# A collected redesign of a transformer-block kernel: on-chip reciprocal-root row, deeper weight rings, side jobs, finer feed-forward order, and own tokens loaded ahead of the first value weights

## The chip, the cores and the metric

One Trainium2 chip, all 8 cores. Every core runs the same program on its own inputs and there is no traffic between cores. The metric is the time in microseconds (us) of the slowest core, as the device reports it. Each core has a matrix engine (PE, with its weight loads PEld), a vector engine (DVE), a scalar engine (ACT), a general engine (POOL), and a queue engine (SP) that issues nearly all transfers from device memory. All of them run side by side and meet only at semaphores.

## The reference

One layer over 1024 tokens of 1024 channels, in float32:

```python
h = rmsnorm(x, norm1_g)
c_a, c_g, p_in, q, k, v = split(h @ w_in)        # 256, 256, 256, 512, 512, 512 columns
y_conv = (silu(layernorm(causal_dwconv31(c_a * sigmoid(c_g))))) @ pw_w + pw_b
y_pool = (trailing mean over 2/4/8/16 tokens - token) @ pool_w * pool_scale
# stick-breaking attention, 8 heads of 64: A[t,s] = sigmoid(z_ts) * prod_{s<j<t} (1 - sigmoid(z_tj)), s < t
x = x + concat(y_conv, y_pool, A @ v) @ w_out
val, gate = split(rmsnorm(x, norm2_g) @ ffn_up)  # 2816 columns each
x = x + (val * gelu(causal_dwconv3(gate))) @ ffn_down
out = rmsnorm(x, final_g)
```

## The kernel before, in words

Each core owns 128 tokens, computes keys and values for all 1024 tokens up to and including its own (padded with zero rows in front), and everything else for its 128 tokens with a small halo. The engines' programs are written by hand, one block for each engine, so the order of work on an engine is the order of its code. Products that need more than one pass are done as three matmuls with rounded high and low parts (`three`, L460; `key_product`, L466): ACT rounds the high part, DVE or POOL subtracts to get the low part.

The stages, in the order of PE:

- **Keys** (L466): 8 row tiles of weights (`w_raw`, a ring of 3 slots) and 16 half tiles of x^T (`x_raw`, a ring of 6). First half of the tokens for all k, then the second half, 192 matmuls. Eight row blocks of x (`xn`, a ring of 2) go to ACT for the sums of squares (L764).
- **The reciprocal root** (L979 to L982): its columns on 128 partitions have to become a row that all partitions see. It is written to device memory as `rstd_scratch` (L316) and read back by a broadcast as `rstd_row`. DVE then scales the eight key banks into `kT` (L999), ACT and POOL round them into `k_hi` and `k_lo` (L784, L397).
- **Own projections** (L501): ten column tiles `own_w` (ring of 6) against the own tokens `xog`. DVE takes them out (L1025). The matmuls of a tile wait for the key bank that they overwrite.
- **Values and attention**: eight value jobs V0 to V7 (24 matmuls each), scores of four head pairs (L531), sigmoids on ACT (L809, L810), a scan and a product on DVE (`stick`, L1051, L1053), transposes back on PE (L557), convolution taps on DVE in between (L1015). Scores of the first pair wait for `q_lo`, made by POOL (L399).
- **Mix**: weighted values AV0 to AV3 (L598), pointwise convolution (L580), pool maps (L572), then the output projection (L643), 8 rows of `wout`.
- **Feed-forward**: six groups of four (the last of two) channel tiles: gate products (L664), value products and down products (L460), transposes (L695), taps on DVE (L1105 to L1115), low parts of the down weights on DVE (L1124, three of four) and on POOL (L449, one of four).
- **End**: squares of the two output halves (L950), the root, and two outputs from SP (L373).

SP's queue is one list too. Relevant here: the own weights and value weights are issued behind the return of the row (L316 and what follows it); `xo`, the own tokens for the residual, is issued after the last weighted values; `val_raw` group 0 after the last transposes; `wout` after V7.

Of the kernel before, what the change touches and what calls it, by code (L numbers as in the profile page):

```python
# [11 lines left out]

# [27 lines left out]
DOWN_V = 3  # L40
# [13 lines left out]
for _name, _n in (("conv_w", 2 * CONV_K), ("conv_b", 2), ("ln_g", 2), ("ln_b", 2),  # L54
# [9 lines left out]
WARM_STEPS = 9  # L64
W_SLOTS = 3
X_SLOTS = 6
HT = TT // 2

JOBS = ["V0", "V1", "V2", "V3", "V4", "V5", "LN_SUM", "V6", "LN_VAR", "V7", "AV0", "PW0", "AV1",
        "PW1", "AV2", "POOL0", "AV3", "POOL1"]  # L70
JOB = {name: n for n, name in enumerate(JOBS)}
JOB_BANK0 = 4

MIX_JOB = ["PW0", "PW1", "POOL0", "POOL1", "AV0", "AV1", "AV2", "AV3"]
MIX_ORDER = (4, 0, 5, 1, 6, 2, 7, 3)
# [6 lines left out]
def build(nc, io):  # L82
    out = io["out"]
    rstd_dram = nc.dram_tensor("rstd_scratch", [1, S], F32).ap()

    with ExitStack() as ctx:
# [29 lines left out]
        rstd = sb(ctx, "rstd", [P, TT])  # L116
        var2 = sb(ctx, "var2", [P, EXT])
# [13 lines left out]
        pool_bd = sb(ctx, "pool_bd", [P, 2, P])  # L131
        sig = sb(ctx, "sig", [P, 2, TAIL])
        conv_u = sb(ctx, "conv_u", [P, 2, TAIL])
        acc = sb(ctx, "acc", [P, 2, 2, EXT])
        ln_sq = sb(ctx, "ln_sq", [P, 2, EXT])
        ln_root = sb(ctx, "ln_root", [P, EXT])
        ln_rstd = sb(ctx, "ln_rstd", [P, EXT])
        pool_in = sb(ctx, "pool_in", [P, 2, PTAIL])
        win_a = sb(ctx, "win_a", [P, 2, PTAIL])
# [20 lines left out]
        with ExitStack() as w:  # L160
            kT = sb(w, "kT", [P, PAIRS, S])
            with ExitStack() as w2:
                own_w = sb(w2, "own_w", [P, OWN_SLOTS, KT, P])
            take = sb(w, "take", [P, 4, S])
            keep = sb(w, "keep", [P, 2, S])
        val_raw = sb(ctx, "val_raw", [P, 2, KT, BANK])
        down_raw_a = sb(ctx, "down_raw_a", [P, 2, D])
        with ExitStack() as w:
            x_raw = sb(w, "x_raw", [P, X_SLOTS, BANK])
            xn = sb(w, "xn", [P, 2, D])  # L170
# [4 lines left out]
        with ExitStack() as w:  # L175
# [4 lines left out]
            xo = sb(w, "xo", [P, KT, EXT])  # L180
# [4 lines left out]
        w_raw = sb(ctx, "w_raw", [P, W_SLOTS, D_ATTN])  # L185
# [4 lines left out]
            squared var_ready root_ready rstd_ready ones_set own_scaled own_ready own_read sig_done u_done halo_set conv_ready  # L190
# [4 lines left out]
            valT_ready inner_done inner_high inner_low down_high down_low_v down_low_p down_done  # L195
            y_ready fin_squared y_gained fin_var fin_root fin_rstd act_step dve_step pool_step""".split()
        s = {n: sem(n) for n in names}
        job_read = [sem(f"job_read{b}") for b in range(2)]
        y_done = [sem(f"y_done{h}") for h in range(2)]
        dma = {}  # L200
        for name, slots in (("vecs", 1), ("consts", 1), ("gains", 1), ("small", 2), ("x", X_SLOTS),
                            ("w", W_SLOTS), ("xn", 2), ("xog", 1), ("own", OWN_SLOTS), ("wout", KT),
                            ("gate", TT), ("val", 2), ("down", 4), ("xo", 1), ("fg", 1), ("rstd_out", 1), ("rstd_row", 1), ("y", 2)):
# [21 lines left out]

        def wait_job_read(eng, name):
# [11 lines left out]

        def wait_down_low(eng, f):

            g, n = divmod(f, GRP)
            if n < DOWN_V:
                eng.wait_ge(s["down_low_v"], DOWN_V * g + n + 1)
            else:
                eng.wait_ge(s["down_low_p"], (GRP - DOWN_V) * g + n - DOWN_V + 1)

        def key_bank(b):

            h, c = divmod(b, PAIRS)
            return c, slice(h * BANK, (h + 1) * BANK)  # L250

# [20 lines left out]
        def _(sp):  # L272
# [3 lines left out]
            def load_weights(k):  # L276

                if k >= W_SLOTS:
                    sp.wait_ge(s["w_low"], k - W_SLOTS + 1)
                load("w", k % W_SLOTS, w_raw[:, k % W_SLOTS, :], io["wk" if k < KT else "wv"][k % KT])  # L280

            def load_x(n):

                h, k = divmod(n, KT)
                if n >= X_SLOTS:
                    sp.wait_ge(s["x_low"], n - X_SLOTS + 1)
                load("x", n % X_SLOTS, x_raw[:, n % X_SLOTS, :], io["xT"][k][:, h * BANK:(h + 1) * BANK])

            def load_rows(t):

                if t >= 2:
                    sp.wait_ge(s["squared"], t - 1)
                load("xn", t % 2, xn[:, t % 2, :], io["xn"][t])
# [951 lines left out]
```

## Time and profile before

| | us |
|---|---|
| median of 3 timed runs | 326.03 (325.03 to 326.69) |
| span of the profiled execution, slowest core (core 0) | 307.1 |
| median minus span: what lies around the span | 18.9 |
| spans of the other seven cores | 300.1 to 305.5 |
| PE busy in the span | 266.8 (87%) |
| DVE busy | 177.7 (58%) |
| ACT busy | 142.8 (46%) |
| POOL busy | 48.2 (16%) |
| DMA moved | 60.46 MB, mean 197 GB/s |

The profile lists no time of its own for the profiled execution apart from its spans, so the median stands beside the span here. A busy share is a mean over stages that have different limits, so the stages have to be looked at one by one. In the rows below a matmul of a 128x512 tile shows about 0.4 us from start to end, but the next one starts about 0.23 us later: they are pipelined.

### The profile page before, as it was taken

How to read it: one execution, taken by the hardware profiler on the slowest of the kernel's cores; microseconds unless marked ns; L12 is line 12 of the kernel's file. 1: busy time of each engine (PE TensorE's matmuls, PEld its weight loads, DVE VectorE, ACT ScalarE, POOL GpSimd, SP SyncE). 2: the span in 40 equal slices, each digit the busy share in tenths (PEclk: the TensorE clock that was granted, in tenths of full speed). 3: DMA queues.
4: the chain of work that ended last, by engine and by line, in shares of the span. 5: the costliest groups of instructions: out<-in, count | busy, mean ns of one | idle time of the engine just before them, and what ended most of it. 6: DMA issues, size and time to landing. Idle time of an engine off the chain costs nothing.

```text
span 307.1 us, 4177 instructions; the slowest of 8 cores (300.1 to 307.1 us)
## 1 busy us (share of the span) xinstructions
PE 266.8 (87%) x1652; PEld 231.0 (75%) x1652; DVE 177.7 (58%) x297; ACT 142.8 (46%) x223; POOL 48.2 (16%) x49
## 2 busy tenths in 40 slices
PE   5999999001998749999999999999999999999992
PEld 5888887001997537788788899989889898898981
DVE  0744401002462977999942023588979698797942
ACT  3645743001623105668556252468074481926732
POOL 0000000250930298000000000304003011030300
PEclk9799999655799978999999999999999999999998
DMA  6999969958968010212213999999999999952301
GB/s 117 279 178 310 279 152 250 22 24 211 323 183 261 2 68 2 83 54 68 70 68 102 279 337 317 342 368 307 332 351 321 340 308 338 330 183 107 139 0 68
DMA packets 20882, 60.46 MB, mean 197 GB/s; under 512 B 3072, under 2 KB 6528, under 8 KB 20224
## 3 DMA queue, kind: packets, MB, share of 16 engines
q1 hardware_dynamic: 20720, 60.20, 68.8%
q8 instruction: 13, 0.21, 0.3%
q14 instruction: 5, 0.04, 0.0%
q10 hardware_dynamic: 144, 0.01, 0.0%
HBM read 59.67 MB, written 0.53 MB: 196 GB/s over the span
## 4 chain that ended last, share of the span: by engine, by line
PE 62%; DMA 25%; DVE 3%; ACT 3%; issue 2%; SPq 2%; POOL 1%; DVEq 0%; ACTq 0%
PE psum L460 35%; PE psum L664 12%; DMA xn<-in_xn 8%; DMA w_raw<-in_wv 7%; DMA rstd_scratch<-rstd 6%; PE psum L643 4%; DMA x_raw<-in_xT 4%; PE psum L557 3%; PE psum L598 3%; PE psum L531 3%; SPq L274 2%; ACT xn L764 2%; DVE w_lo L965 1%; PE psum L695 1%; POOL xog L444 1%
## 5 line engine op out<-in xcount | busy, mean ns | idle before, releaser
L501 PE MATMUL psum<-xog,own_w 128*128 128x160 f32 (+2 forms) x160 | 22.5, 305 | 23.3 <-DVE kT L999 22.8
L664 PE MATMUL psum<-x1g,gate_w 128*128 128x130 f32 x352 | 40.8, 275 | 0.0
L501 PEld LDWEIGHTS psum<-xog,own_w 128*128 128x128 f32 x160 | 21.9, 204 | 24.1 <-issue 23.2
L664 PEld LDWEIGHTS psum<-x1g,gate_w 128*128 128x128 f32 x352 | 40.0, 191 | 0.0
L1078 DVE TENSOR_TENSOR val_lo<-val_raw,val_hi 128x1024 fp32r<-128x1024 f32 (+1 forms) x24 | 25.6, 1129 | 20.4 <-ACT val_hi L897 20.4
L460 PE MATMUL psum<-w_hi,x_hi 128*128 128x512 f32 x64 | 26.2, 410 | 2.4 <-DVE pool_in L1025 2.4
L466 PE MATMUL psum<-x_hi,w_hi 128*128 128x512 f32 x64 | 25.0, 400 | 2.6 <-ACT x_hi L759 2.6
L449 POOL TENSOR_TENSOR down_lo<-down_raw_b,down_hi 128x1024 fp32r<-128x1024 f32 x5 | 13.3, 2667 | 79.5 <-ACT down_hi L921 79.5
L466 PE MATMUL psum<-x_lo,w_hi 128*128 128x512 f32 x64 | 25.6, 400 | 0.0
L466 PE MATMUL psum<-x_hi,w_lo 128*128 128x512 f32 x64 | 25.5, 399 | 0.0
L460 PE MATMUL psum<-w_lo,x_hi 128*128 128x512 f32 x64 | 25.4, 397 | 0.0
L460 PE MATMUL psum<-w_hi,x_lo 128*128 128x512 f32 x64 | 25.4, 397 | 0.0
L965 DVE TENSOR_TENSOR w_lo<-w_raw,w_hi 128x512 fp32r<-128x512 f32 x16 | 12.7, 803 | 19.5 <-ACT w_hi L754 19.5
L1051 DVE TENSOR_TENSOR_SCAN keep<-keep 128x1024 f32<-128x1024 f32 (+1 forms) x9 | 20.3, 2253 | 3.7 <-ACT keep L810 3.7
L897 ACT ACTIVATE val_hi<-val_raw 128x1024 fp32r<-128x1024 f32 (+1 forms) x24 | 21.6, 975 | 0.0
L972 DVE SCALAR_TENSOR_TENSOR x_lo<-x_raw,gains,x_hi 128x512 fp32r<-128x512 f32 x16 | 11.8, 750 | 13.8 <-ACT x_hi L759 13.8
L999 DVE TENSOR_TENSOR kT<-psum,rstd_row 128x512 f32<-128x512 f32 x8 | 4.9, 680 | 23.8 <-DMA rstd_row<-rstd_scratch 23.8
L460 PE MATMUL psum<-val_hi,x_hi 128*128 128x512 f32 (+1 forms) x48 | 18.5, 386 | 0.0
L754 ACT ACTIVATE w_hi<-w_raw 128x512 fp32r<-128x512 f32 x16 | 10.1, 630 | 17.9 <-DMA w_raw<-in_wv 14.2
L460 PE MATMUL psum<-val_hi,x_lo 128*128 128x512 f32 (+1 forms) x48 | 18.1, 376 | 0.0
L460 PE MATMUL psum<-val_lo,x_hi 128*128 128x512 f32 (+1 forms) x48 | 18.1, 376 | 0.0
L1015 DVE SCALAR_TENSOR_TENSOR acc<-conv_u,vecs,acc 128x130 f32<-128x130 f32 x58 | 17.3, 366 | 0.0
(152 smaller groups left out, 530.0 us busy)
## 6 DMA issues: line engine op xcount, KB each, us to landing
gate_w<-in_gate_w SPq DMA_DIRECT2D x22, 512.0 KB, 13.7
val_raw<-in_val_w SPq DMA_DIRECT2D x5, 2048.0 KB, 14.1
down_raw_a<-in_down_w SPq DMA_DIRECT2D x12, 512.0 KB, 9.2
own_w<-in_own_w SPq DMA_DIRECT2D x10, 512.0 KB, 8.3
down_raw_b<-in_down_w SPq DMA_DIRECT2D x10, 512.0 KB, 8.5
x_raw<-in_xT SPq DMA_DIRECT2D x16, 256.0 KB, 7.7
xn<-in_xn SPq DMA_DIRECT2D x8, 512.0 KB, 5.0
wout<-in_wout SPq DMA_DIRECT2D x8, 512.0 KB, 11.4
```

Of the source, the lines that this page charges most:

```text
L449: tt(down_part(1, f), quarters(down_raw[f % 4]), down_part(0, f).bitcast(F32), ALU.subtract).then_inc(s["down_low_p"], 1)
L460: ins = mm(dst, lhs[a], rhs[b], start=(first and n == 0), stop=(last and n == 2))
L466: return mm(bank[PAIRS * h + c].rearrange("p (t n) -> p t n", n=P), (w_hi, w_lo)[a][:, k, c * P:(c + 1) * P], (x_hi, x_lo)[b][:, HT * h:HT ...
L501: ins = mm(bank[j % 8][:, 0:TAIL - t0], own_w[:, j % OWN_SLOTS, k, :], xog[:, k, t0:], start=(k == 0), stop=(k == KT - 1))
L643: ins = mm(bank[j // 2][:, (j % 2) * 256:(j % 2) * 256 + EXT], wout[:, k, j * P:(j + 1) * P], mixT[:, k, :], start=(n == 0 and j % 2 == 0) ...
L664: ins = mm(bank[4 + m % 2][:, i * 256:i * 256 + EXT], gate_w[:, (f + i) % TT, k, :], x1g[:, k, :], start=(k == 0 and i == 0), stop=(k == K ...
L897: A(val_hi[:, k, 0:n], val_raw[:, g % 2, k, 0:n], ACT.Copy).then_inc(s["val_high"], 1)
L965: tt(w_lo[:, k % KT, :], w_raw[:, k % W_SLOTS, :], w_hi[:, k % KT, :].bitcast(F32), ALU.subtract).then_inc(s["w_low"], 1)
L972: stt(x_lo[:, tiles, k, :], x_raw[:, n % X_SLOTS, :].rearrange("p (t n) -> p t n", n=P), gains[:, 0, k:k + 1], x_hi[:, tiles, k, :].bitcas ...
L1015: ins = stt(total, rows, w, total, ALU.mult, ALU.add)
L1051: own.done(nc.vector.tensor_tensor_scan(back, back, back, 1.0, ALU.mult, ALU.bypass))
L1078: tt(val_lo[:, k, 0:n], val_raw[:, g % 2, k, 0:n], val_hi[:, k, 0:n].bitcast(F32), ALU.subtract).then_inc(s["val_low"], 1)
```

## The change

- **Start.** 14 warm-up steps on PE for 9. All eight key weight tiles have slots of their own (`wk_raw`), the eight `xn` blocks too, so those loads wait for nothing. The order of the x half tiles is 0, 8, 1, 2, ..., 7, 9, ..., 15 (`X_ORDER`). PE does the first k of the second half of the tokens for three banks early, and then the second half bank by bank. `xog` is no longer loaded; POOL makes it from `x_raw` as the tiles pass.
- **The row.** `rstd_scratch` and its two transfers are gone. The root is computed in two halves of four columns. For each half DVE makes diagonal matrices of its high and low part, PE multiplies ones with them (two matmuls of 512 columns), and DVE copies the bank into `rstd_row`. The second half's copy and its four key banks come after the low parts of five value weight tiles on DVE.
- **Weights.** The value weights' ring has 5 slots (3 plus two small tiles). SP issues own and value weights alternately once the eight low parts of the key weights are made.
- **Queries, taps.** `q_lo` moves from POOL to DVE. Convolution taps are spread as 6, 3, 3, 18, and then 5 behind each `stick` (before: 8, 27, then 4).
- **Side jobs.** The layer norm's sums and the pool maps leave the value jobs' two banks for banks 2 and 3. Transposes of odd heads go into the middle of a value job, those of the halo into the middle of V7.
- **Mix.** Order of the rows (2, 3, 4, 0, 5, 1, 6, 7), interleaved with the weighted values. The first two rows' weights are loaded early into a free half of `v_nat`.
- **Own tokens.** `xo` shares memory with the ring of the value weights and is loaded ahead of value weights group 0.
- **Feed-forward.** Gate pairs, value chunks and down tiles are ordered one by one. POOL makes no low parts. The last two down tiles are loaded into gate slots. The residual's transposes use the transpose form.
- **End.** Root straight from the two sums, two DVE steps fewer, the first output half issued by ACT.

The core of the diff:

```diff
-WARM_STEPS = 9
-W_SLOTS = 3
+WARM_STEPS = 14
+W_RING = 3
+W_SLOTS = W_RING + 2
+X_ORDER = [0, KT] + [n for n in range(2 * KT) if n not in (0, KT)]
+EARLY_BANKS = 3
-MIX_ORDER = (4, 0, 5, 1, 6, 2, 7, 3)
+MIX_ORDER = (2, 3, 4, 0, 5, 1, 6, 7)
...
@@ SP @@
-            sp.wait_ge(s["rstd_ready"], 1)
-                sp.dma_start(rstd_dram.rearrange("o (t p) -> p (o t)", p=P), rstd[:]).then_inc(dma["rstd_out"][0], 16)
-            load_own(1)
-            sp.wait_ge(dma["rstd_out"][0], 16)
-            load("rstd_row", 0, rstd_row[:], rstd_dram.to_broadcast((P, S)))
+            sp.wait_ge(s["w_low"], KT)
+            for j in range(W_SLOTS):
                 load_own(j)
+                load_weights(KT + j)
+            load_own(OWN_SLOTS - 1)
+            for k in range(KT + W_SLOTS, 2 * KT):
                 load_weights(k)
+            for j in range(OWN_SLOTS, NOWN):
+                load_own(j)
...
             sp.wait_ge(s["tr_ready"], 2 * (HEADS + 1))
+            sp.wait_ge(s["w_low"], 2 * KT)
+            load("xo", 0, xo[:], io["xT"][:, :, S - EXT:].rearrange("k p t -> p k t"))
             load_val(0)
             sp.wait_ge(s["job_ready"], JOB["V7"] + 1)
-            for k in MIX_ORDER:
+            for k in MIX_ORDER[EARLY:]:
                 load("wout", k, wout[:, k, :], io["wout"][k])
             sp.wait_ge(s["job_ready"], JOB["AV3"] + 1)
-            load("xo", 0, xo[:], io["xT"][:, :, S - EXT:].rearrange("k p t -> p k t"))
...
@@ PE @@
+            def rstd_rows(h, b):
+                pe.wait_ge(s["diag_ready"], h + 1)
+                pe.wait_ge(s["ones_rounded"], 1)
+                for part in range(2):
+                    ins = mm(bank[b], ones_r[:], diag[:, part].rearrange("p t n -> p (t n)"), start=(part == 0),
+                             stop=(part == 1))
+                ins.then_inc(s["row_ready"], 1)
...
+                if j == ROW_OWN:
+                    pe.wait_ge(s["k_read"], ROW_BANK + 1)
+                    rstd_rows(1, ROW_BANK)
+                elif j == ROW_OWN + 1:
+                    pe.wait_ge(s["row_read"], 2)
...
@@ DVE @@
+            row_scale(0)
+            keys_out(0, 7)
+            row_scale(1)
+            for k in range(KT, KT + W_SLOTS):
+                w_low(k)
+            keys_out(1, ROW_BANK)
...
+            def keys_out(h, b):
+                dve.wait_ge(s["row_ready"], h + 1)
+                nc.vector.tensor_copy(rstd_row[:, h * BANK:(h + 1) * BANK], bank[b]).then_inc(s["row_read"], 1)
+                dve.wait_ge(s["row_read"], h + 1)
+                for n in range(PAIRS * h, PAIRS * (h + 1)):
+                    c, cols = key_bank(n)
+                    dve.wait_ge(s["k_ready"], n + 1)
+                    tt(kT[:, c, cols], bank[n], rstd_row[:, cols], ALU.mult).then_inc(s["k_read"], 1)
...
+            for g in range(NG - 2):
+                if g > 0:
+                    inner_out(g)
+                    inner_low(g)
+                for f in group_tiles(g):
+                    down_low(f)
...
+                gate_taps(2 * g + 2)
+                val_low(g + 2, (0, 1))
+                gate_taps(2 * g + 3)
+                val_low(g + 2, (2, 3))
```

## Rows read from the trace of the kernel before

**Rows 1.** Spans and granted clock of the cores.
```profile
core 0: 307.1 us, clock 0.941
```

**Rows 2.** The chain of waits of core 0: start us, us, what.
```profile
51.37 17.43 DMA rstd_scratch<-rstd
...
101.34 5.73 PE psum L460 x24
107.06 4.79 issue
...
123.62 5.54 PE psum L460 x24
...
130.03 1.60 PE psum L531 x12
...
131.85 0.88 PE psum L557 x8
...
180.83 12.97 PE psum L643 x116
...
227.48 1.78 PE psum L727 x16
```

**Rows 3.** Busy times by stage, core 0: us, engines (instructions), granted clock, DMA share, GB/s.
```profile
9.10:53.10 44.00, 43.99 (x189) 35.96 (x187) 16.33 (x27) 25.02 (x41) 0.00 (x0) 0.97 1.06 244
...
20.00:25.00 5.00, 5.00 (x23) 4.14 (x23) 2.10 (x3) 2.07 (x3) 0.00 (x0) 1.00 0.89 151
...
53.10:75.90 22.80, 0.00 (x0) 0.00 (x0) 0.81 (x2) 0.02 (x1) 5.80 (x9) 0.56 0.81 72
...
76.00:80.00 4.00, 4.00 (x16) 4.00 (x17) 3.97 (x7) 4.00 (x7) 3.41 (x3) 0.52 1.01 358
...
170.90:193.80 22.90, 22.90 (x259) 21.80 (x259) 4.63 (x4) 8.55 (x15) 0.00 (x0) 1.00 0.98 318
193.80:301.10 107.30, 107.21 (x682) 95.19 (x681) 86.84 (x141) 57.55 (x81) 15.69 (x9) 1.00 0.78 264
```

**Rows 4.** Who waited for whom, core 0: total us, times, longest us.
```profile
PE psum L501 <- DVE kT L999: 22.8, 1, 22.8
...
PE psum L460 <- DVE pool_in L1025: 2.4, 1, 2.4
```

**Rows 5.** The order of time, PE, the start and the own projections.
```profile
7.67 1.66 PE L466 MATMUL psum<-x_hi,w_hi 128*128 128x512 f32 x4 [2.60 <-ACT x_hi L759]
...
75.93 18.38 PE L501 MATMUL psum<-xog,own_w 128*128 128x160 f32 x128 [22.84 <-DVE kT L999]
```

**Rows 6.** The order of time, DVE, one head of the attention.
```profile
126.91 2.28 DVE L1051 TENSOR_TENSOR_SCAN keep<-keep 128x1024 f32<-128x1024 f32 x1
129.23 1.23 DVE L1053 TENSOR_TENSOR take<-take,keep 128x1023 f32<-128x1023 f32 x1
130.37 1.15 DVE L1015 SCALAR_TENSOR_TENSOR acc<-conv_u,vecs,acc 128x130 f32<-128x130 f32 x4
```

**Rows 7.** Groups of instructions by line and shape: busy us, mean ns, idle before.
```profile
L965 DVE TENSOR_TENSOR w_lo<-w_raw,w_hi 128x512 fp32r<-128x512 f32 x16 | 12.7, 803 | 19.5 <-ACT w_hi L754 19.5
...
L754 ACT ACTIVATE w_hi<-w_raw 128x512 fp32r<-128x512 f32 x16 | 10.1, 630 | 17.9 <-DMA w_raw<-in_wv 14.2 <-DMA w_raw<-in_wk 2.3 <-DMA gains<-in_gains 1.3
...
L999 DVE TENSOR_TENSOR kT<-psum,rstd_row 128x512 f32<-128x512 f32 x8 | 4.9, 680 | 23.8 <-DMA rstd_row<-rstd_scratch 23.8
...
L399 POOL TENSOR_TENSOR q_lo<-q,q_hi 128x512 fp32r<-128x512 f32 x1 | 6.4, 6388 | 18.4 <-ACT q_hi L833 18.4
...
L449 POOL TENSOR_TENSOR down_lo<-down_raw_b,down_hi 128x1024 fp32r<-128x1024 f32 x5 | 13.3, 2667 | 79.5 <-ACT down_hi L921 79.5
...
L1124 DVE TENSOR_TENSOR down_lo<-down_raw_b,down_hi 128x1024 fp32r<-128x1024 f32 x5 | 12.6, 2514 | 0.0
...
L1124 DVE TENSOR_TENSOR val_lo<-down_raw_a,val_hi 128x1024 fp32r<-128x1024 f32 x2 | 2.4, 1214 | 0.0
```

**Rows 8.** The order of time, the end of the kernel.
```profile
303.91 0.82 SPq L373 DMA_DIRECT2D out<-fg  x2
```

More of the change, by code:

```diff
@@ L11 @@
 from contextlib import ExitStack
+from itertools import islice
 import concourse.bass as bass
@@ L39 @@
 NG = -(-FT // GRP)
-DOWN_V = 3
 FFN_K = 3
@@ L455, in _, with three @@
             mm = nc.tensor.matmul
-            def three(dst, lhs, rhs, first, last):
+            def three(dst, lhs, rhs, first, last, **check):
                 for n, (a, b) in enumerate(((0, 0), (0, 1), (1, 0))):
-                    ins = mm(dst, lhs[a], rhs[b], start=(first and n == 0), stop=(last and n == 2))
+                    ins = mm(dst, lhs[a], rhs[b], start=(first and n == 0), stop=(last and n == 2), **check)
                 return ins
@@ new lines, in _, with gate_pair @@
+            weighted_values(0)
+            pointwise(0)
+            weighted_values(1)
+            mix_rows(0)
+            pointwise(1)
+            weighted_values(2)
+            mix_rows(1)
+            mix_rows(2)
+            weighted_values(3)
+            for n in range(3, KT):
+                mix_rows(n)
+            def gate_pair(m):
+                f = 2 * m
+                if m >= 2:
+                    pe.wait_ge(s["gate_read"], m - 1)
+                for i in range(2):
+                    pe.wait_ge(dma["gate"][(f + i) % TT], 16 * ((f + i) // TT + 1))
+                for k in range(KT):
+                    if f == 0:
+                        pe.wait_ge(s["x1g_done"], k + 1)
+                    for i in range(2):
+                        ins = mm(bank[4 + m % 2][:, i * 256:i * 256 + EXT], gate_w[:, (f + i) % TT, k, :], x1g[:, k, :],
+                                 start=(k == 0 and i == 0), stop=(k == KT - 1), skip_group_check=True)
+                ins.then_inc(s["gate_ready"], 1)
+                if f == 0:
+                    pe.wait_ge(s["sum2_set"], 1)
+                    mm(bank[6][:, 0:EXT], ones[:], sum2[:], start=True, stop=True).then_inc(s["sum2_ready"], 1)
@@ L769, in _ @@
             act.wait_ge(dma["gains"][0], 16)
-            for n in range(2 * KT):
+            for n in X_ORDER:
                 if n < KT:
@@ L773, in _ @@
                 x_high(n)
-                if n >= KT and n % 2 == 1:
-                    squares((n - KT) // 2)
-            for t in range(KT // 2, TT):
-                squares(t)
-            act.wait_ge(s["var_ready"], 1)
-            A(root[:], var[:], ACT.Sqrt).then_inc(s["root_ready"], 1)
+            for h in range(2):
+                for t in range(HT * h, HT * (h + 1)):
+                    squares(t)
+                roots(h)
             warm_up(ACT.Sigmoid)
@@ L984, in _ @@
             dve.wait_ge(dma["gains"][0], 16)
-            for n in range(2 * KT):
+            for n in X_ORDER:
                 if n < KT:
@@ L1008, in taps @@
+            last_tap = {}
+            def taps(count):
+                for i, k in islice(tap_order, count):
                     rows, w, total = conv_u[:, i, k:k + EXT], vcol("conv_w", i * CONV_K + k), acc[:, i, k % 2, :]
```

652 lines of the change are left out of this document (385 added, 267 removed).

## The prediction, made before the kernel was changed

> **What bounds the kernel now.** First the spans: core 0 is the slowest with 307.1 us [rows 1], so the sum follows core 0. What lies around the span is 326.03 - 307.1 = 18.9 us, and I keep that constant. Then the chain of waits, in order of time, with the busy times by stage beside it. They show four different kernels in a row:
> - Keys, to 53.1 us: PE is busy 43.99 of 44.00 us and moves no faster if data comes earlier [rows 3].
> - From 53.10 to 75.90 PE does nothing [rows 3]. The chain names the write of the root's column to device memory, 17.43 us [rows 2], and the waits show PE's first own projection idle for 22.8 us behind the first scaled key bank [rows 4]. The clock was granted at 0.52 in the first 4 us after it, practically the lower level, 1.2 GHz [rows 3].
> - Own projections and value weights, 75.9 to 101.34, where the first value job starts [rows 2].
> - From 101.34 to the end PE carries the chain. One hole is left: 4.79 us ahead of the scores [rows 2], while POOL takes 6.388 us for `q_lo` [rows 7]. In the feed-forward stage PE is busy 107.21 of 107.30 us [rows 3]: only less PE work can shorten it.
>
> **Start and keys.** The count of key products stays 192. Two root rows add 4 matmuls of 512 columns; the stage's 44.00 us for x189 is 0.23 each [rows 3], so +0.9. Before, PE idled 2.60 us ahead of the first product [rows 5], and the stage's mean clock was 0.97, that is some 0.03 x 44 = 1.3 us of loss [rows 3]. Five more warm-up steps fill most of that hole: I take -1.2 (between 0 and -1.9). Keys end at 53.1 + 0.9 - 1.2 = 52.8. Is the first row in time? Its diagonals need four blocks of x. 8.6 MB come before it is whole (key weights 2.1, x halves 4.2, constants 0.2, four blocks 2.1), at 244 GB/s [rows 3] from 2 us on it is there at 37, and with a square, a root and eight small and two wide DVE steps the diagonals are ready at about 42.5. PE asks for them 8.6 us ahead of the keys' end, at 44.2. Margin 1.7, cost 0.
>
> **Own projections.** Eight tiles took 18.38 us [rows 5]; 4 us of it at half clock [rows 3] cost 2.0, so 16.4, and two more of the shortest kind 1.8 each: 20.0. One wait is new. The fourth own tile waits for the second root row, whose copy on DVE stands behind five low parts of value weights. Behind that copy wait the four key banks, with them the own tiles 4 to 7, and ACT's and POOL's `k_hi` and `k_lo`. Bytes ahead of the fifth value tile: 10.9 MB up to the small vectors (in at 46.7 by 244 GB/s), and 5 x 0.786 = 3.93 MB, for which I take the 318 GB/s of [rows 3]: 59.1, landed at 60.1. Then ACT's rounding 0.63, DVE's low part 0.70 and a copy 0.68 [rows 7], with handovers 62.3. PE is there after three tiles and a root row, 52.8 + 6.4 + 0.45 = 59.6. Stall 2.7, from 0 (rate of 358 GB/s as in 76 to 80 us [rows 3] and more) to 6.5 (244 GB/s throughout). Two idle stretches of nearly this length had different ends: that of 2.60 us ahead of the first product [rows 5] cost clock, that of 2.4 us ahead of V0 [rows 4] did not. I take half of 1.4: +0.7. The last own tile: 18.2 MB in all are in at 46.7 + 7.3/0.318 = 69.7, needed at 74. So V0 starts at 52.8 + 20.0 + 2.7 + 0.7 = 76.2 for 101.34: **-25.1**.
>
> **Values and attention.** From 101.34 to 123.62 are two value jobs and two scores [rows 2]. At full clock they are 5.54 and 130.03 to 131.85 = 1.82 each [rows 2]: 14.7. The rest, 22.28 - 14.7 = 7.6, is the 4.79 us hole and the low clock behind it. With `q_lo` on DVE (one pass like the low part, 0.70) right behind the last query bank, it is ready 2 to 3 us after V0's start, 5.5 are there: **-7.6**. The rest of the stage is PE work that stays. DVE is the cover. A head cost it 4.52 us (2.28 + 1.23 + 1.15 less overlap [rows 6]), and becomes 4.79 with the fifth tap, where PE takes (5.54 + 1.82 + 2 x 0.88)/2 = 4.56. Head 0 can start at V0 + 9.2; head 5 is ready at +36.7, and PE wants it in the middle of V5, at +41.9. Heads 6, 7 and the halo have margins of 6.4, 6.1 and 5.8. Without this cover each late microsecond would count fully.
>
> **Mix.** PE's work only changes places. The first row whose weights come after V7 is wanted 10.3 us behind V7's end. Issued from 3.6 us ahead of it: own tokens 0.53, value group 0 2.1, this row 0.52 MB, at 318 GB/s [rows 3] 9.9 us, so landed at +7.3. Moving the own tokens ahead makes group 0 1.7 us later; it lands at +5.7 and ACT wants it at +13.9. Cost 0, but 3 us of margin is all there is.
>
> **Feed-forward.** The transposes of the residual took 1.78 for 16 passes [rows 2], those of a head's half 0.88 for 8 with one pass each [rows 2]; eight in that form: **-0.9**. The new order must not uncover DVE or ACT. DVE was busy 86.84 us [rows 3] over 5.5 groups, 15.8 each; with the handovers to and from ACT that the new order puts between value chunks, taps and inner part I come to 17.7 a group, PE needs 18.7 (four down tiles, a value group, two gate pairs, a transposition), the first down tile of a group has its low part 2 to 3 us early, and the last group's inner low part is 0.6 us early. DVE gets five more low parts of 1.214 us, but loses what it lost to POOL: with POOL's own product at 2.667 us, DVE's beside it took 2.514 us instead of 1.214 [rows 7]. That is 5 x 1.3 = 6.5 saved for 6.1 added.
> Advanced Engine Details and Errata of the Trainium skill, VectorE Performance Modes, says that one of the two SBUF ports of VectorE is shared with GpSimd and that instructions of both block one another. The trace agrees. By that rule `k_lo` on POOL would also slow DVE's low parts of value weights; here most of these wait for data anyway.
>
> **End.** The outputs were issued by SP one behind the other, 0.82 us for both [rows 8]; on two queues one of 0.4 goes. Two DVE hops go, 0.2 each, with a handover: **-0.9** (0 to -1.2).
>
> **Sum**: -25.1 - 7.6 - 0.9 - 0.9 = -34.5; 326.0 - 34.5 = **291.5 us**.
>
> **Rivals.**
> - *Transfers bound the front.* For it: in the keys stage the engines were full at 244 GB/s, and at 151 GB/s from 20 to 25 us [rows 3]. Against it: 318 and 358 GB/s in other stretches. With 244 GB/s throughout the fifth value tile lands at 63.8, the last own tile at 46.7 + 29.9 + 1 = 77.6, and V0 starts at 79.4 to 81: +3 to +5, 295 to 296.5. Chance 0.20. DMA: Bandwidth & Descriptors of the Trainium skill, Bandwidth, gives each of two streaming cores about 358 GB/s; by that there would be no stall and 288.
> - *DVE bounds the feed-forward.* Its 17.7 of 18.7 us leave 1.0; a handover chain ACT, DVE, ACT for the inner part that is 2 us longer uncovers 1 us per group, five times: 296. For it: DVE was busy 86.84 of 107.3 [rows 3] and each order is now fixed tile by tile. Chance 0.10.
> - *It does not do what it says in the front.* The row still comes late (a second half behind five weight tiles) and POOL's hole returns as a DVE one: half the two large terms' gain beyond the round trip is lost, 300. Chance 0.03.
> - *Slower.* All front loads run at the rate of the 20 to 25 us stretch, since nothing throttles them now and eight cores ask at once: 18.2 MB at 151 GB/s are in at 122, V0 starts at 124, 48 us behind the forecast: 339. It decides from an average under 18.2 MB/109 us = 167 GB/s. Against it: 244 over the whole stage. Chance 0.02.
> - The forecast itself: 0.65, own range 288 to 294.
>
> **How the numbers follow.** The likeliest is 291.5. Low end: no stall, no clock loss and a full gain at start and end give 287.4. High end: transfers late and DVE late together give 300. Below 0.5% (1.6 us, what a measurement of this kernel can tell from none) on either side of 326 nothing but a large mishap leads: a third of the third rival's 0.03 goes to no change, the last rival's 0.02 to slower, so faster 0.97, same 0.01, slower 0.02.
>
> **What would show it.** PE's first own projection right behind the last key product with no gap; V0 at about 76 us, one wait of 2 to 3 us ahead of the fourth own tile, ended by a DVE copy of the row; no hole ahead of the first scores and full clock from there to the end; PE busy over 99% of the feed-forward stage, POOL without work there. The forecast is wrong if V0 starts after 80 us, if value jobs show gaps of waiting for `stick`, or if the feed-forward stage (from the last output-projection product to the last down product, 107.3 us) is not within 106 to 107.5.

## The result and the profile after

The changed kernel takes 275.01 us (median of 5 runs, 274.65 to 278.3); the kernel before, timed beside it, 326.4 (325.03 to 328.13). The ratio is 0.8444, with an interval of 0.8387 to 0.85. The forecast was 291.5 with a range of 287 to 300: the sign is right, the time lies 12 us below the range. The ratio did not repeat: on later occasions the kernel before took 310 to 315 us, and beside one of these (314.24) the kernel after took 277.82, ratio 0.881. The spans of the five executions at 325 to 328 are not on record; single executions of the same kernel on later occasions took as long (326.22, 327.19) when the cores of one die ran at a lower granted clock, and whether the five were of that kind can't be told.

The profiled execution took 278.3 us. Its spans, the slowest core and two others:

```profile
core 0: 276.5 us, clock 0.985
core 1: 267.9 us, clock 0.996
core 3: 267.2 us, clock 0.994
```

Two things are to be seen. The time is 1.8 us more than the slowest span, where the forecast had kept 18.9 us. And half of the cores (1, 3, 4 and 6) need 267 to 268 us, the others 271 to 276.5. In the run that gave the median the slowest span was 273.2.

The chain of waits of core 0 after (start us, us, what), which answers to [rows 2]:

```profile
54.17 4.35 PE psum L616 x32
58.52 0.47 PE psum L584 x2
58.99 15.44 PE psum L616 x128
74.43 5.48 PE psum L546 x24
79.91 1.59 PE psum L648 x12
...
136.81 14.28 DMA wout<-in_wout
151.14 3.14 PE psum L755 x16
...
165.86 3.67 PE psum L784 x32
```

The write of the root's column, 17.43 us in [rows 2], is gone. The own projection (L616) follows right on the last key product, the second root row (L584) lies inside it and nothing waits, V0 starts at 74.43, and its scores (L648) come without the hole of 4.79 us. A new row is there: 14.28 us for a tile of the output projection's weights.

The same by stage, windows of core 0 after (window, length, busy us and count of PE, PEld, DVE, ACT, POOL, granted clock, DMA share, GB/s), as [rows 3]:

```profile
8.28:54.17 45.89, 45.89 (x196) 37.84 (x197) 24.97 (x47) 28.59 (x48) 9.64 (x11) 0.96 0.98 306
54.17:74.43 20.26, 20.26 (x164) 20.17 (x163) 17.11 (x36) 6.26 (x13) 9.14 (x7) 1.00 0.55 166
74.43:136.79 62.36, 62.36 (x350) 49.38 (x351) 51.16 (x79) 36.83 (x62) 6.61 (x15) 1.00 0.23 77
136.79:165.86 29.07, 25.57 (x265) 24.17 (x266) 5.84 (x7) 8.49 (x16) 0.72 (x2) 0.94 0.90 284
165.86:270.82 104.96, 104.91 (x663) 92.94 (x662) 82.67 (x145) 56.43 (x80) 1.63 (x3) 1.00 0.74 257
```

For a fair difference one boundary of the forecast has to be mended. It put the end of the mix at 193.80, where the chain of [rows 2] leaves the products of L643. The timeline of PE in the kernel before shows that they went on:

```profile
192.73 2.40 PE L643 MATMUL psum<-mixT,wout 128*128 128x130 f32 x20
194.99 1.69 PE L664 MATMUL psum<-x1g,gate_w 128*128 128x130 f32 x13
```

The last output product ended at 192.73 + 2.40 = 195.13. At 193.80 only the first bank was released, and the chain went with the addition that this let go. A piece of the chain ends where the next one is let go, not where the engine's work ends. With that, core 0:

| stretch | before | after | difference | forecast |
|---|---|---|---|---|
| to the start of V0 | 101.34 | 74.43 | -26.9 | -25.1 |
| V0 to the end of V7 | 69.6 | 62.4 | -7.2 | -7.6 |
| mix, to the last output product | 24.2 | 29.1 | +4.9 | 0 |
| feed-forward, to the last down product | 106.0 | 105.0 | -1.0 | -0.9 |
| end | 6.0 | 5.7 | -0.3 | -0.9 |
| span | 307.1 | 276.5 | -30.6 | -34.5 |

### The profile page after: what moved, and what is told of

Read it like the earlier page. It is cut to its first block, busy times and chain, and to the rows that moved or that the text cites. A ratio compares the mean times of both kernels' runs of the same rounds, so it can differ in the third digit from the quotient of the medians.

```text
span 276.5 us, 4207 instructions; the slowest of 8 cores (267.2 to 276.5 us)
## 1 busy us (share of the span) xinstructions
PE 264.3 (96%) x1658; PEld 229.6 (83%) x1658; DVE 184.0 (67%) x318; ACT 141.2 (51%) x224; POOL 28.6 (10%) x44
## 4 chain that ended last, share of the span: by engine, by line
PE 90%; DMA 7%; ACT 1%; issue 0%; DVE 0%; SPq 0%; DVEq 0%; ACTq 0%
PE psum L546 38%; PE psum L552 16%; PE psum L784 14%; PE psum L616 7%; DMA wout<-in_wout 5%; PE psum L755 4%; PE psum L674 3%; PE psum L648 2%; DMA x_raw<-in_xT 2%; PE psum L715 1%; PE psum L813 1%; PE psum L660 1%; PE psum L584 0%; PE psum L682 0%; PE psum L651 0%
## 5 line engine op out<-in xcount | busy, mean ns | idle before, releaser
L784 PEld LDWEIGHTS psum<-x1g,gate_w 128*128 128x128 f32 x352 | 40.6, 191 | 0.5
L546 PE MATMUL psum<-w_hi,x_lo 128*128 128x512 f32 x64 | 25.1, 392 | 0.0
L1037 ACT ACTIVATE val_hi<-val_raw 128x1024 fp32r<-128x1024 f32 (+1 forms) x24 | 21.6, 975 | 0.0
L616 PEld LDWEIGHTS psum<-xog,own_w 128*128 128x128 f32 x160 | 20.0, 190 | 0.2
L616 PE MATMUL psum<-xog,own_w 128*128 128x160 f32 (+2 forms) x160 | 20.1, 287 | 0.0
L1204 DVE SCALAR_TENSOR_TENSOR acc<-conv_u,vecs,acc 128x130 f32<-128x130 f32 x58 | 19.4, 398 | 0.0
L1138 DVE SCALAR_TENSOR_TENSOR x_lo<-x_raw,gains,x_hi 128x512 fp32r<-128x512 f32 x16 | 12.4, 791 | 9.8 <-ACT x_hi L888 9.7
L1067 ACT ACTIVATE hidden<-hidden 128x256 f32<-128x256 f32 x11 | 4.6, 415 | 25.6 <-DVE hidden L1309 25.6
L888 ACT ACTIVATE x_hi<-x_raw,gains 128x512 fp32r<-128x512 f32 x16 | 11.4, 725 | 10.4 <-DMA x_raw<-in_xT 10.1
L546 PE MATMUL psum<-down_hi,inner_hi 128*128 128x512 f32 x40 | 16.3, 407 | 0.0
L552 PEld LDWEIGHTS psum<-x_hi,w_hi 128*128 128x128 f32 x64 | 12.2, 192 | 4.7 <-ACT x_hi L888 2.1
```

The lines of the kernel that those rows point to most:

```text
L546: ins = mm(dst, lhs[a], rhs[b], start=(first and n == 0), stop=(last and n == 2), **check)
L552: return mm(bank[PAIRS * h + c].rearrange("p (t n) -> p t n", n=P), (w_hi, w_lo)[a][:, k, c * P:(c + 1) * P], (x_hi, x_lo)[b][:, HT * h:HT ...
L616: ins = mm(bank[own_bank(j)][:, 0:TAIL - t0], own_w[:, j % OWN_SLOTS, k, :], xog[:, k, t0:], start=(k == 0), stop=(k == KT - 1))
L784: ins = mm(bank[4 + m % 2][:, i * 256:i * 256 + EXT], gate_w[:, (f + i) % TT, k, :], x1g[:, k, :], start=(k == 0 and i == 0), stop=(k == K ...
L888: A(x_hi[:, HT * h:HT * (h + 1), k, :], x_raw[:, at % X_SLOTS, :].rearrange("p (t n) -> p t n", n=P), ACT.Copy, scale=gains[:, 0, k:k + 1] ...
L1037: A(val_hi[:, k, 0:n], val_raw[:, g % 2, k, 0:n], ACT.Copy).then_inc(s["val_high"], 1)
```

## Experiments

### What lies around the span, and the round trip

The first theory for the gap of 12 us was that the scratch tensor, or its write, made the 18.9 us around the span, and went with it. One kernel takes it from the kernel before, one puts it into the kernel after.

b_row_in (the keys are scaled by another row, read from another input):

```diff
-    rstd_dram = nc.dram_tensor("rstd_scratch", [1, S], F32).ap()
-                sp.dma_start(rstd_dram.rearrange("o (t p) -> p (o t)", p=P), rstd[:]).then_inc(dma["rstd_out"][0], 16)
-            load("rstd_row", 0, rstd_row[:], rstd_dram.to_broadcast((P, S)))
+            load("rstd_row", 0, rstd_row[:], io["final_g"].to_broadcast((P, S)))
```

> The kernel before, with the row read from an input of the same size instead of the scratch tensor in device memory: the write of the column and the scratch tensor are gone, the keys are scaled by another row than the reference's. Theory A (the 17 us that vanished around the span belong to the scratch tensor or to the write into it): the time minus the slowest span falls from about 19 to about 2 us, and the span falls by the 17.4 us write less what own weights and value weights then wait for, to some 292 to 296; time 294 to 298. Rival B (the time around the span is another of the change's edits, as the output issued by ACT): the difference stays near 19, time 311 to 315.

Measured: 295.6 us beside 313.32 for the kernel before, ratio 0.9414 (0.9379 to 0.9449), so -17.7. PE's wait in front of the own projection on core 5, its slowest, as [rows 4]:

```profile
PE psum L497 <- DVE kT L995: 10.0, 1, 10.0
```

10.0 us are left of 22.8 (core 0 of the kernel before). The time is 2.0 us above the slowest span, and so it is in every run of the kernel before beside it (313.32 in the median). In these runs nothing like 18.9 us lies around the span, with or without the round trip.

a_scratch (the kernel after, with the write of the column put back, late, and nobody reading it):

```diff
+    rstd_dram = nc.dram_tensor("rstd_scratch", [1, S], F32).ap()
+            sp.wait_ge(s["rstd_ready"], 2)
+                sp.dma_start(rstd_dram.rearrange("o (t p) -> p (o t)", p=P), rstd[:]).then_inc(dma["rstd_out"][0], 16)
```

> The changed kernel, with the scratch tensor declared again and the reciprocal root's 1024 single elements written into it by SP behind the small tables, where nothing on the chip waits for it until the end; nobody reads it. Theory A: the span stays within 1.5 us of the changed kernel's 273 and the time rises by about 17 us, to 291 to 293. Rival B: time stays at 275 to 276.

Measured: 279.87, ratio 0.8924, time less slowest span 1.8. The tensor and its write put nothing around the span; that theory is refuted. They do cost something inside it: the spans are 276.7 to 279.1, where at most 274.5 was expected, and on cores 0, 1, 3 and 6 PE waits 2.1 to 3.2 us ahead of scores, which no core of the kernel after does. No run separates the write from the wait that it puts into SP's list.

b_same (the kernel before, unchanged) was to give spans and a profile beside those:

> The kernel before again, unedited, with a profile of its own beside its times. Expected: time minus slowest span 2.0 us in every run, so that the 18.9 us which the prediction kept as lying around the span are not there; the span itself is 305 to 312 or 324, by the chip, and the profile shows in which stage the difference to 307.1 lies. Theory H: in the stretch from the last key product to the first own projection, the round trip of the row through device memory. Rival I: spread over all transfer-bound stretches.

Measured: 315.18 beside 314.24 (ratio 1.0039), 2.0 above the slowest span, spans of 305.2 to 310.0. The chain of core 0 has `DMA rstd_scratch<-rstd` at 17.92 us, close to the 17.43 of [rows 2]; on the other cores it is between 10.9 and 19.4.

b_row_in2 repeated b_row_in, in the hope of a chip on which the kernel before takes 326:

> The kernel before without the round trip of the row through device memory: the row is read from another input, so the keys are scaled by another row. A repetition, to see whether what it saves grows with the time that the kernel before takes beside it. If the 13 us by which the first timing of the kernel before is longer than its later ones lie in the round trip, then beside a kernel before at 326 this one stays at 295 to 296 (ratio 0.907); if they lie elsewhere, it moves with it (ratio 0.94). Beside a kernel before at 313 to 315 both say 295 to 297, and nothing is told apart.

Measured: 293.49 beside 310.18, ratio 0.9476 (0.9429 to 0.9523). The kernel before was not at 326, so it tells nothing apart, as said ahead. On five occasions the kernel before took 326.4, 313.32, 314.24, 314.31 and 310.18; the kernel after took 275.01 on the first and 277.82 on the third. Where the 12 us of the first occasion lay stays open: none of its five executions has spans on record. That the round trip alone can differ by 8 to 11 us is to be seen in the profiled execution of b_taps (below, the longest of its eleven): the write of the column took 22.9 us on core 5, and PE waited 29.6 us there for the first scaled key bank, 18.1 to 21.6 on the other seven cores.

### Transfers under the key products

a_loads_late (the loads of value and own weights are issued only when both halves of the root are there):

```diff
             sp.wait_ge(s["w_low"], KT)
+            sp.wait_ge(s["rstd_ready"], 2)
             for j in range(W_SLOTS):
```

> The changed kernel, with SP's own weights and value weights held back until both halves of the reciprocal root are made, about 51 us, which is nearly where the kernel before issued its first of them. Theory (part of the gain ahead of the first value job is the transfers' overlap with the key products, not the row): the first own tile waits 4 to 6 us, the fourth behind the row and its five weight tiles until 66 to 69, the first value job starts at 82 to 88 instead of 71 to 74, time 286 to 291. Rival (the row was all, transfers keep up at 300 GB/s anyway): under 4 us more.

Measured: 286.99, ratio 0.9158 (0.9082 to 0.9235). That is 9.2 above a_same (below), and 8.8 and 10.1 above a_warm9 and a_res_mm, which were timed beside it. The chain of core 0:

```profile
54.07 10.50 DMA own_w<-in_own_w
64.56 5.64 issue
70.20 15.61 PE psum L617 x112
85.81 5.47 PE psum L547 x24
```

The key products end when they did (54.07), and then PE waits; V0 starts at 85.81 for 74.43. So the front owes some 9 to 11 us to transfers that run beside key products. The rest of its 26.9 us is close to the 17.7 of b_row_in; no run takes both away together, so the split is a reading of two single edits.

a_warm9 (`WARM_STEPS = 9` for 14):

> The changed kernel with 9 warm-up steps again. Theory: the granted clock falls to its lower level around the first key products and costs 1 to 1.9 us there on the cores where it does; the time rises by 0 to 1.5, less than its spread. Rival: the first products wait for data in both, so nothing.

Measured: 278.22, ratio 0.887 (0.880 to 0.894), 0.4 from a_same, within their spread. The time tells no effect of the five warm-up steps. The traces do hint at one: the keys end at 52.7 us in the mean of the eight cores, where four profiles with 14 steps have 51.4 to 52.1, and from 6 to 50 us the granted clock is 0.96 on three cores, where after and a_same have one such core each.

### The hole ahead of the first scores

a_qlo_pool puts `q_lo` back on POOL, behind `k_lo`, in the kernel after (in DVE's list the two lines go, in POOL's they come).

> The changed kernel, with the low part of the queries made by the general engine again instead of the vector engine. Theory: the hole ahead of the first scores comes back. The general engine took 6.4 us for it, of which 3.2 are left uncovered behind the first value job, plus the half clock after it; V0's start to V7's end grows from 62.4 to 66 to 70 us and the time by 3.5 to 7.5. Rival: with the vector engine less loaded in that stretch the general engine needs only 1.3 us (as for the low parts of keys, 1.332 us for as many elements) and nothing changes.

Measured: 277.74, ratio 0.8803, as a_same. Two rows of the timeline of core 4, its slowest (start us, us, engine):

```profile
72.81 9.03 DVE L1206 SCALAR_TENSOR_TENSOR acc<-conv_u,vecs,acc 128x130 f32<-128x130 f32 x18
73.64 1.37 POOL L493 TENSOR_TENSOR q_lo<-q,q_hi 128x512 fp32r<-128x512 f32 x1 [7.76 <-ACT q_hi L975]
```

POOL now takes 1.37 us for what took it 6.388 in [rows 7], on all eight cores. DVE's 18 taps take 0.50 each in the mean, with POOL at `q_lo` and then at small products beside them. The move to DVE was not what closed the hole.

b_qlo_dve does the opposite in the kernel before: `q_lo` on DVE behind the last query bank, nothing else.

```diff
                 own_out(OWN_Q + p, q[:, p, :], EXT)
+            dve.wait_ge(s["q_high"], 1)
+            tt(q_lo[:], q[:, :, HALO:], q_hi[:].bitcast(F32), ALU.subtract).then_inc(s["q_low"], 1)
```

> The kernel before, with the low part of the queries made by the vector engine right behind the last query bank, instead of by the general engine. Theory (the hole of 4.79 us ahead of the first scores and the half clock after it are owed to the general engine's 6.4 us): the stretch from the first value job's start to the first product of the third value job falls from 22.3 to 15 to 16 us and the time by 6 to 7.5, ratio 0.976 to 0.981. Rival (another wait stands right behind it, such as the squeeze or the scan, since the general engine was no obstacle in the changed kernel with the same edit undone): under 3 us.

Measured: 313.78, ratio 0.9993 (0.995 to 1.0036): nothing gained. PE's wait on core 1, and DVE's timeline before it:

```profile
PE psum L527 <- ACT keep L806: 4.3, 1, 4.3
```

```profile
104.82 1.10 DVE L1040 TENSOR_TENSOR q_lo<-q,q_hi 128x512 fp32r<-128x512 f32 x1 [0.70 <-ACT q_hi L829]
105.84 9.19 DVE L1011 SCALAR_TENSOR_TENSOR acc<-conv_u,vecs,acc 128x130 f32<-128x130 f32 x23
...
116.26 2.28 DVE L1049 TENSOR_TENSOR_SCAN keep<-keep 128x1024 f32<-128x1024 f32 x1
118.58 1.23 DVE L1051 TENSOR_TENSOR take<-take,keep 128x1023 f32<-128x1023 f32 x1
```

The hole of 4.8 us is gone, and one of 4.3 (2.7 to 2.9 on three cores) stands before the second pair of scores. The first scan waits behind the taps, ACT waits for its `take`, PE for ACT. And the taps got dearer: 23 of them take 9.19 us, where they took 6.17 in the kernel before, while POOL was held up over `q_lo`. DVE's timeline of core 0 before:

```profile
103.75 0.88 DVE L1025 TENSOR_TENSOR q<-psum,rstd_row 128x130 f32<-128x130 f32 x4
104.55 6.17 DVE L1015 SCALAR_TENSOR_TENSOR acc<-conv_u,vecs,acc 128x130 f32<-128x130 f32 x23
```

b_taps takes eight of those 27 taps away from there: 19 behind `q_lo`, five a head instead of four.

```diff
-            taps(0, CONV_K)
-            taps(1, 4)
+            taps(0, 19)
...
-                if u < HEADS - 1:
-                    taps(1, 4)
+                left = 5
+                if u == 0:
+                    taps(0, 4)
+                    left = 1
+                if u < HEADS - 1:
+                    taps(1, left)
```

> The kernel before with two edits: q_lo on DVE right behind the last query bank, and behind it 19 of the convolution's taps instead of 27, the other eight spread over the heads (five a head instead of four). With q_lo alone moved, the hole of 4.8 us ahead of the first scores went and one of 4.3 us came ahead of the second pair of scores, because the 27 taps, now 0.40 us each, stood ahead of the first scan. Theory (it is the taps ahead of the first scan): eight taps fewer are 3.2 us, the second hole shrinks from 4.3 to about 1.1 us, the time falls by about 3 us against the kernel before, ratio about 0.990. Rival (the wait moves on to a later head, since a head then costs DVE 4.5 to 5.5 us of which PE gives 4.6): a wait of 3 us or more in a later head, ratio 1.00.

Measured: 307.37 beside 310.18, ratio 0.9913 (0.9881 to 0.9946), -2.8. PE's wait on core 0:

```profile
PE psum L527 <- ACT keep L806: 2.5, 1, 2.5
```

It shrank by 1.8 of the 3.2 us expected (2.5 us is also the longest wait on six of the other seven cores), and no later head waits on core 0. So the taps ahead of the first scan make a part of that wait. What is left of it, 2.5 us, fits the other difference of the two orders: in the kernel before the query banks are read from 103.75 on, 2.4 us behind V0's start; in the kernel after the last of them is read at V0's start (74.43), as its core 0 shows:

```profile
74.47 0.29 DVE L1213 TENSOR_TENSOR q<-psum,rstd_row 128x130 f32<-128x130 f32 x1 [0.80 <-PE psum L616]
75.46 1.09 DVE L1238 TENSOR_TENSOR q_lo<-q,q_hi 128x512 fp32r<-128x512 f32 x1 [0.70 <-ACT q_hi L973]
76.48 7.85 DVE L1204 SCALAR_TENSOR_TENSOR acc<-conv_u,vecs,acc 128x130 f32<-128x130 f32 x18
```

Three differences of the orders can close the hole: the queries ready at V0, 12 taps ahead of the query banks (for eight), and 18 taps behind them (for 27). The third is tested and gives a part; the first is read from the timelines, the second is not tested, and that the three together are the whole is not shown.

### The output projection's weights

PE's wait on core 0 after:

```profile
PE psum L755 <- DMA wout<-in_wout: 3.5, 1, 3.5
```

The six late tiles on core 0 and on core 1, which didn't wait (first and last issue; us from issue to landing, min/median/max), and the windows of each over the same stretch:

```profile
L361 SPq DMA_DIRECT2D wout<-in_wout x6: 327/502/740, 136.8 to 139.6; - x6
DMA to landing us min/median/max: 14.3/16.3/17.9
134.00:151.00 17.00, 13.63 (x149) 11.91 (x147) 0.59 (x2) 4.23 (x16) 0.00 (x0) 1.00 0.82 242
```

```profile
L361 SPq DMA_DIRECT2D wout<-in_wout x6: 328/431/431, 133.5 to 135.8; - x6
DMA to landing us min/median/max: 8.3/11.7/14.1
134.00:151.00 17.00, 17.00 (x204) 15.93 (x201) 1.63 (x2) 4.69 (x10) 0.00 (x0) 1.00 0.97 330
```

a_same (the kernel after, unchanged, beside the next ones):

> The changed kernel again, unedited, beside the kernel before on one chip. In the first comparison the kernel before took 326.4 us where its profile spans 307.1, in the later ones 313.3 with spans of 311.3 at the median, 2.0 less. Theory F (the changed kernel does not depend on which chip or session it meets, the one before does): 275 to 276 again while the one before takes 311 to 328, ratio 0.84 to 0.88. Rival G (the chips differ for both kernels alike): the changed kernel moves with the one before, to 264 beside 313, ratio 0.844 again.

Measured: 277.82, ratio 0.881 (0.8745 to 0.8875); cores 1, 2, 5 and 7 wait for a tile. Seven profiled kernels keep this order of loads (after, a_same, a_scratch, a_warm9, a_res_mm, a_qlo_pool, a_loads_late), with four pairs of neighbours each (0 and 1, 2 and 3, 4 and 5, 6 and 7). In all 28 pairs the core that issues its tiles later from its own start waits, and in 27 of them it alone. That fits two neighbours sharing what they load from; their start times against each other aren't in the traces, so it isn't shown.

a_val_last (value group 0 issued behind the six tiles instead of ahead of them):

> The changed kernel, with value group 0 issued behind the six late output-projection tiles instead of ahead of them. Theory C (these tiles come late because 2.1 MB of value weights are ahead of them in the queues): PE's wait in the mix stage, 3.5 to 6 us on cores 0, 2, 5 and 7, goes on all cores, the slowest span falls from 273 to 268 and the time by 4 to 5 us, to 270 to 271. Rival D (the tiles are late because the memory rate of a pair of cores falls there, whatever the order): the wait stays over 2 us on some cores and the time changes by less than 1.5 us. If group 0 itself is now late, ACT's first rounding of it starts after the last weighted values and the feed-forward stage grows.

Measured: 278.44, ratio 0.8885. The wait for the tiles is gone and another is there on every core, 2.6 to 4.9 us. The chain of core 1:

```profile
138.31 17.66 DMA val_raw<-in_val_w
...
161.71 0.35 DVE x1T L1279
...
162.17 0.41 ACT x1g L1044
```

`val_low(0)` stands ahead of `x1T` in DVE's order, and its data land at 155.97, some 21 us behind V7's end (134.52 on core 1), where the forecast had ACT want them at +13.9. The room that group 0 has does not cover six tiles.

a_xo_late (the own tokens loaded behind AV3, as before the change):

```diff
-            load("xo", 0, xo[:], io["xT"][:, :, S - EXT:].rearrange("k p t -> p k t"))
             load_val(0)
...
             sp.wait_ge(s["job_ready"], JOB["AV3"] + 1)
+            load("xo", 0, xo[:], io["xT"][:, :, S - EXT:].rearrange("k p t -> p k t"))
```

> The changed kernel, with the own tokens loaded behind the last weighted values as before the change, instead of ahead of value group 0. Theory C: 0.53 MB less ahead of the output-projection tiles, so the slow cores' wait shrinks by 1.7 us and the time by 1 to 1.7 us, if the residual add does not wait for the own tokens now (they are needed about 10 us after their issue; a landing took 6.2 us here, 11.6 before). Rival E: the add waits for them on some cores, and the time rises by 1 to 4 us.

Measured: 272.49 (271.58 to 273.42), ratio 0.8691 (0.8663 to 0.8719). No core waits for a tile; core 2 waits 0.5 us for `x1g`, since the own tokens come late.

a_xo_mid puts them between: right behind the six tiles.

> The changed kernel, with the own tokens issued right behind the six late output-projection tiles, neither ahead of value group 0 (as changed) nor behind the last weighted values (the run before this: 272.5 us). Theory C: PE's wait in the mix stage is gone on nearly all cores, and the residual add does not wait either (one core of the run before waited 0.5 us in its first gate product); 272 us or up to 0.7 less, and 2.5 to 4 less than the unedited changed kernel beside it. Rival E2: value group 0 plus tiles fill the queues so that the own tokens land no earlier; within 0.5 of 272.5.

Measured: 271.74 (271.59 to 272.22), ratio 0.8635 (0.8586 to 0.8685), 6.1 below a_same beside it.

> The changed kernel with the own tokens loaded behind the six tiles of the output projection instead of ahead of value group 0; a repetition on another chip. Expected 271 to 273 with no wait for a tile of the output projection on any core, if the 6 us gained before hold from chip to chip; 275 and more with such waits on some cores, if it was that chip's.

Measured, on another chip: 270.87, ratio 0.8762 (0.8719 to 0.8806); spans 267.4 to 269.0. All that PE waits for on core 0 over 0.5 us:

```profile
PE psum L559 <- POOL ones L473: 1.0, 1, 1.0
PE psum L552 <- ACT x_hi L888: 1.0, 1, 1.0
```

The own tokens, half a megabyte, moved behind the value group and the six tiles make eight equal cores of four fast and four slow ones. This version beats both kernels.

### The residual's transposes

a_res_mm makes them ordinary products again (`is_transpose=True` left out).

> The changed kernel, with the residual's eight transposes as ordinary products with the identity again. Theory: these eight take 1.78 us instead of 0.87 and the feed-forward stage becomes 0.9 us longer, 105.9 for 105.0; the rest of the 2.3 us by which this stage shrank stays. Rival: the order ahead of them changes too and the stage is back at 107.3.

Measured: 276.86, ratio 0.8824 (0.873 to 0.8919), nothing to be told in the time. On its core 0 the feed-forward goes from 161.19 to 267.07, 105.88 for 104.96 us, and its chain has this row:

```profile
187.97 1.78 PE psum L849 x16
```

In the kernel after it is 0.87 for 8. The 0.9 us are there.

## Why the prediction was right or wrong

- **Around the span: wrong, and nearly the whole miss.** The step is the first sentence: 326.03 - 307.1 = 18.9, kept constant. Every run whose spans are known shows 1.7 to 2.2, the kernel after 1.8. By that the execution of [rows 1] took some 309, not 326, and the median was set against the span of another execution; its own time is not on record, so this is inferred. By spans the forecast was 307.1 - 34.5 = 272.6, and 273.2 came; with 2.0 around it the time would have been 274.6. That this is so near is in part two errors that cancel (front and mix).
- **Start and keys: 1.4 us late on core 0.** Keys ended at 54.17 (forecast 52.8). The step is the warm-up's -1.2. On core 0 it did not come: the 14 steps ended at 6.36, the first product had its data only at 8.28 (7.67 before), PE idled 1.92 us in front of it, and then the granted clock was 0.54 up to 12.00.

```profile
8.28:12.00 3.72, 3.72 (x9) 2.96 (x10) 3.68 (x6) 3.54 (x6) 1.20 (x1) 0.54 1.04 389
```

  On core 1 PE did not wait there, and its keys ended at 50.89.
- **Own projections: the stall of 2.7 us and its clock loss of 0.7 did not come.** The first cause is the transfer rate. I took 244 GB/s and then 318; the keys stage moved 306 in the mean. DMA: Bandwidth & Descriptors of the Trainium skill, Bandwidth, gives each of two streaming cores about 358 GB/s. The forecast's estimate by that figure had no stall, and none came, but the stage's mean rate stayed below it, at 306. The fifth value tile (`w_raw_c`) was there by 55.27, when ACT rounded it, where the forecast had it landed at 60.1. The copy of the second row came only 2 us earlier than forecast, since the last link was DVE and not a transfer:

```profile
53.83 4.59 DVE L1131 TENSOR_TENSOR w_lo<-w_raw,w_hi 128x512 fp32r<-128x512 f32 x3 [1.76 <-ACT w_hi L882]
55.27 0.61 ACT L882 ACTIVATE w_hi<-w_raw_c 128x512 fp32r<-128x512 f32 x1
58.34 0.68 DVE L1131 TENSOR_TENSOR w_lo<-w_raw_b,w_hi 128x512 fp32r<-128x512 f32 x1
58.95 0.68 DVE L1131 TENSOR_TENSOR w_lo<-w_raw_c,w_hi 128x512 fp32r<-128x512 f32 x1
59.55 0.68 DVE L1174 COPY rstd_row<-psum 128x512 f32<-128x512 f32 x1
```

  The first three low parts took 1.53 us each, with `k_lo` on POOL beside them up to 57.88, and the next two 0.68; "here most of these wait for data anyway" was wrong. The copy started at 59.55 and ended at 60.23. With PE at the fourth own tile at 59.6, as forecast, 0.6 us of stall would have been left; with the late keys it came there at about 61 and waited for nothing. So a part of the missing stall is luck. The stage took 20.26 for the 20.0 without a stall. The rival "transfers bound the front" is out.
- **Values and attention: the size right (-7.2 for -7.6), the cause wrong.** "With `q_lo` on DVE" gained nothing alone (b_qlo_dve) and could be taken back (a_qlo_pool). The step that failed is the credit given to the last link of the hole: nothing was worked out for what stands behind it, the query banks and 27 taps ahead of the first scan. The price list of DVE was off too: `q_lo` took 1.09, not 0.70, and taps got dearer once POOL's small products ran beside them, 0.40 for 0.27.
- **Mix: wrong, +4.9 for 0.** The step is "9.9 us at 318 GB/s, landed at +7.3, 3 us of margin". The tile came 14.3 us behind V7's end and was wanted at +10.8, as forecast (10.3). The first of these issues came at 134.1, 2.7 us ahead of V7's end for the 3.6 forecast. 17 us for 3.15 MB from there is 185 GB/s for them; the core moved 242 in all, as the next tiles were in flight too, and its neighbour 330. The idle 3.5 us then cost clock: 0.94 over the stage. On a core without the wait the stage is short: 23.7 us on core 0 of a_warm9 (134.31 to 158.01). Moving the own tokens ahead, priced at nothing because group 0 had room, costs 4 to 6 us of the kernel's time (6.1 by a_xo_mid beside a_same, 4.1 by a_xo_mid2 and the first median, from two occasions).
- **Feed-forward: right,** -1.0 for -0.9, by a_res_mm nearly all from the transposes (0.92). The sign set for it ("not within 106 to 107.5") was set from the wrong boundary and is no test. DVE held (PE is busy 104.91 of 104.96 us, which ends the rival in which it bounds the stage), and its low parts behave as forecast. Groups of DVE and POOL after:

```profile
L1317 DVE TENSOR_TENSOR down_lo<-down_raw_a,down_hi 128x1024 fp32r<-128x1024 f32 x10 | 11.9, 1220 | 0.8 <-ACT down_hi L1060 0.8
L1131 DVE TENSOR_TENSOR w_lo<-w_raw,w_hi 128x512 fp32r<-128x512 f32 x6 | 7.5, 1280 | 4.0 <-ACT w_hi L882 4.0
L1131 DVE TENSOR_TENSOR w_lo<-wk_raw,w_hi 128x512 fp32r<-128x512 f32 x8 | 5.5, 686 | 5.4 <-ACT w_hi L882 5.4
L491 POOL TENSOR_TENSOR k_lo<-kT,k_hi 128x512 fp32r<-128x512 f32 x8 | 11.4, 1459 | 23.6 <-ACT k_hi L916 23.6
```

  With no product of POOL beside them the down low parts take 1.220 us for the 2.514 of [rows 7]. The price shows up elsewhere: six of the value weights' low parts, most of them beside POOL's `k_lo`, take 1.280 us in the mean, and the key weights' 0.686. Advanced Engine Details and Errata of the Trainium skill, GPSIMD Details, has POOL share a read and a write interface with DVE, in conflict with DVE instructions in a 2-port mode or with two SBUF inputs. The low parts and the taps have two such inputs, and the runs agree, in both directions.
- **End:** -0.3 for -0.9. The steps are the two DVE hops and the second queue, and the traces of core 0 show where two thirds of them went. From the start of the last squares (L1113, L950 before) to the scaling of the first output half by ACT, the time fell from 2.07 to 1.82 us, since the root took 0.30 for 0.20 and one DVE step 0.22 for 0.16. The second queue saved 0.4 of issue, but both outputs then landed 2.5 and 2.7 us behind their issue, for 2.0 and 2.3 before.

## To carry to other kernels

Before a time is laid around a span, take both from the same execution; a median from elsewhere can be 13 us off (326.4 on one occasion, 313.3 on the next). A load moved ahead of others is priced by what it delays, at the rate that the slowest core gets while all load, not by its own room: 0.5 MB ahead of a value group and six tiles cost 4 to 6 us where 3 us of margin had been worked out. And when the last link before a hole is taken away, work out the next scan, copy or product in that engine's order, at the durations it has beside a busy neighbour.

## What the hardware showed that was not expected

- A write of 128 x 8 single elements (4 KB) to device memory took 9.8 to 17.4 us by core in one execution of the kernel before, and up to 22.9 in b_taps; without the round trip the kernel took 17.7 us less.
- DVE and POOL don't give way in a fixed share: with `q_lo` on POOL beside 23 taps, POOL took 6.39 us and DVE 0.27 a tap; in another order (a_qlo_pool) POOL took 1.37, one tap beside it 1.29, and the 18 taps 0.50 in the mean.
- The kernel before took 310 to 326 us by occasion, the one after 275 to 278.
